# Half of the output projection in three float32r passes, and one product for the mean of the residual

## The chip, the core and the metric

The kernel runs on one core of a Trainium2 chip. The metric is device time in microseconds for one execution of the whole program. TensorE (PE) multiplies matrices, VectorE (DVE) and ScalarE (ACT) work elementwise, GpSimd (POOL) does small work and issues some transfers, and SyncE (SP) issues the weight transfers. Each engine runs its own instructions in order and waits on semaphores for the others.

## What is computed

It is one step of a decoder of two layers for 288 tokens (256 of a prompt, 32 of samples), model width 1024. Per layer:

```python
z = h @ p['w_in'][i]                       # 1024 -> 2048, split into four mixers A, B, C, D
...                                        # conv + LayerNorm (A), gMLP (B), short conv (C), pooling (D)
mix = jnp.concatenate([y_a, y_b, y_c, y_d], axis=-1) @ p['w_out'][i]
h = layer_norm(ALPHA * h + mix, p['ln_mix_g'][i], p['ln_mix_b'][i])
f = dense_swiglu(...) if i % 2 == 0 else moe_swiglu(...)      # moe: top 2 of 8 experts
h = layer_norm(ALPHA * h + f, p['ln_ffn_g'][i], p['ln_ffn_b'][i])
```

## The kernel before

Everything is held transposed: 128 channels on the partitions, 288 tokens along the free axis, so a row of 1024 channels is 8 blocks of 128x288. Weights come in 1 MB chunks (128x2048 float32) through a ring of six slots. SP issues the chunks in the order of the list `stream`: per layer eight of `w_in`, four of `w_out`, then the feed-forward's, and it waits for each slot until its last chunk is used up.

Nearly all products are taken in three float32r passes. For that a chunk is cut in two: ACT rounds it into `w_hi` (`cut` on ACT), DVE subtracts to get `w_lo` (`cut` on DVE), and the activations are cut likewise into `x_hi` (`cut_rows` on ACT) and `x_lo` (`cut_one` on DVE). `w_parts` on TensorE then runs hi·hi, hi·lo and lo·hi. There are three buffers for cut chunks (SPLIT = 3), and the cuts are numbered in order (`cut_no`).

The output projection is the exception. The chunks of `w_out` are listed in `whole`: they are used straight from the ring as full float32 products (`project`, L576). A layer has 8 output blocks d and 8 input blocks k, taken two at a time in four chunks j in the order `Y_ORDER` = 6, 7 (mixer D), 4, 5 (C), 2, 3 (B), 0, 1 (A). Mixer A comes last, since its 31-tap depthwise convolution is long: DVE does it as 62 instructions per layer (`taps`, L1204), put between everything else that it does in the mixer. TensorE's order at the end of a mixer is: chunk 0 and chunk 1 for seven of the output blocks (`EARLY`), with the mean of mixer A's LayerNorm (`ln_a`, L452) after the fifth block of chunk 1; chunk 2 with the variance sum (L462) and the spread of 1/std (L471) between; the eighth output block (`D_ORDER[7]`) for chunks 0 to 2; and chunk 3 for all eight blocks, each of which releases DVE's residual instruction (`residual`, L1063). The mean of the residual (L452 on `r`) is eight products by a constant matrix, one for each block, put between the projection's products two blocks behind.

What follows the mixer waits for this: the LayerNorm `mix`, then the dense feed-forward in layer 0 and routing and the experts in layer 1.

Of the kernel before, what the change touches and what calls it, by code (L numbers as in the profile page):

```python
# [35 lines left out]
MB = 2  # L36
# [79 lines left out]
def build(nc, t_in, t_out):  # L116
    ctx = ExitStack()
    with ctx:
# [64 lines left out]
        v_tok, at = part(work, at, TT, MB * P)  # L183
        assert at <= FB * TOKENS
# [81 lines left out]
        w_out_done, ramp_done, wide_done = sem("w_out_done"), sem("ramp_done"), sem("wide_done")  # L266
        proj_ready, r_ready = sem("proj_ready"), sem("r_ready")
# [42 lines left out]
        OUT_CHUNKS = [k // FPC for k in Y_ORDER[::FPC]]  # L310

        stream, whole = [], []
        proj_uses = 0
        for layer in range(DEPTH):
            for j, c in enumerate(Z_CHUNKS):
                stream.append((in_chunk(t_in["w_in"][layer], c), z_ready, 16 * layer + FPC * (j + 1)))
            for j, c in enumerate(OUT_CHUNKS):
                whole.append(len(stream))
                done = (w_out_done, 3 * layer + j + 1) if j < 3 else (proj_ready, KB * (proj_uses + 1))
                stream.append((down_rows(t_in["w_out"][layer], c), *done))  # L320
            proj_uses += 1
            if layer == 0:
                for g in range(GROUPS):
                    stream.append((in_chunk(t_in["w_ff_gate"][0], g), gate_ready, FPC * (g + 1)))
                    stream.append((in_chunk(t_in["w_ff_up"][0], g), up_ready, FPC * (g + 1)))
                for g in range(GROUPS):
                    done = (down_chunk, FPC * (g + 1)) if g < GROUPS - 1 else (proj_ready, 8 * proj_uses + 8)
                    stream.append((down_rows(t_in["w_ff_down"][0], g), *done))
                proj_uses += 1
# [3 lines left out]

        split = [c for c in range(START) if c not in whole]
# [40 lines left out]
        def in_cuts(stage):  # L375

            return KB * ["in", "mix0", "ffn0"].index(stage)
# [10 lines left out]
        def _(sp):  # L388
# [5 lines left out]
            for c, (src, _, _) in enumerate(stream):  # L394
                if c >= SLOTS and c - SLOTS in whole:
                    sp.wait_ge(stream[c - SLOTS][1], stream[c - SLOTS][2])
                elif c >= SLOTS:
                    sp.wait_ge(lo_done, cut_no(c - SLOTS) + 1)
# [5 lines left out]
            held = [p for p in range(SLOTS) if START + p - SLOTS in whole]  # L404
            sp.wait_ge(lo_done, CUT0)

            def load_item(i, expert):
                for p, (kind, g, half) in enumerate(item_chunks):
                    c = START + p
                    if p in held:  # L410
                        sp.wait_ge(stream[c - SLOTS][1], stream[c - SLOTS][2])
# [32 lines left out]
        def _(pe):  # L444
            mm = nc.tensor.matmul

            def ln_sums(name, x, sq, weights, ready):

                n, nb = LNS.index(name), LN_BLOCKS[name]
                for j, b in enumerate(D_ORDER if name[:3] == "mix" else range(nb)):  # L450
                    ready(j)
                    last = mm(bank[MEAN_BANK[name]][:, 0:TOKENS], weights[:, :], x[:, b, :], start=(j == 0),  # L452
                              stop=(j == nb - 1))
                    if name[:3] == "mix" and j < nb - 1:
                        yield
# [60 lines left out]
            def mixer(layer, c0):  # L516
# [65 lines left out]
                arrived(pe, c1)  # L582
                pe.wait_ge(y_d, MB * (layer + 1))
                for d in EARLY:
# [4 lines left out]
                    project(d, 0)  # L589
                arrived(pe, c1 + 1)  # L590
                for n, d in enumerate(EARLY):
                    project(d, 1)
                    if n == 4:
                        next(ln_a)
                arrived(pe, c1 + 2)
# [7 lines left out]
                for j in range(3):  # L603
# [209 lines left out]
        def _(act):  # L813
# [27 lines left out]
            def cut(c):  # L841
# [6 lines left out]
                if n >= SPLIT:  # L848
                    before_it = split[n - SPLIT]
                    act.wait_ge(stream[before_it][1], stream[before_it][2])  # L850
# [6 lines left out]
            def mixer(layer, c0):  # L857
# [20 lines left out]
                ln_gain(f"v{layer}", gv, vn, vec_at("ln_v_g", layer), vec_at("ln_v_b", layer))  # L878
                for b in range(MB):
                    act.wait_ge(mapped_d, 2 * layer + b + 1)  # L880
                    A(y[:, 6 + b, :], bank[4 + b][:, 0:TOKENS], ACT.Copy,
                      scale=v_at("pool_scale", layer, b)).then_inc(y_d, 1)
                act.wait_ge(v_turned, 2 * layer + 1)
# [129 lines left out]
        def _(dve):  # L1013
# [45 lines left out]
            def residual(use, order=range(KB)):  # L1059

                for n, d in enumerate(order):
# [3 lines left out]
                                           op1=ALU.add).then_inc(r_ready, 1)  # L1065

            def mixer(layer, c0):
# [152 lines left out]
                gated()  # L1220
                sample_prods()
# [4 lines left out]
                taps(16, 20)  # L1226
                gate_b()
                taps(20, TAPS_A)
# [26 lines left out]
            residual(0, D_ORDER)  # L1255
# [28 lines left out]
            residual(2, D_ORDER)  # L1284
# [362 lines left out]
```

## Time and profile before

| what | value |
|---|---|
| median of 3 runs | 1622.67 us (1622.17 to 1623.14) |
| the profiled execution | 1623.09 us, span 1621.3 us |
| busy, share of the span | PE 96%, DVE 74%, ACT 58%, POOL 4% |
| mixer of layer 0 / layer 1, from its first product to the centring of its residual | 35.70 to 137.55 us / 442.47 to 544.06 us |
| granted TensorE clock, mean | 0.98 |

The span is what lies between the first and the last instruction; 1.8 us lie around it. Busy shares are means over stages with different limits, so the two mixers are read by themselves.

### The profile page before, as it was taken

The numbers are of one execution on the slowest core, as the hardware profiler recorded it, in microseconds if no ns is written. First come the engines' busy times: TensorE is split into PE (matmuls) and PEld (weight loads), VectorE is DVE, ScalarE is ACT, GpSimd is POOL, SyncE is SP. The second block draws the span as 40 slices with busy tenths as digits, with TensorE's granted clock in tenths as the row PEclk, the third lists the DMA queues.
The fourth block names the chain that finished last, engine by engine and source line by source line (L and its number), as shares of the span: only waits on it lengthen the run. The fifth ranks groups of instructions, "written<-read, shape, count | busy, mean of one in ns | idle before, by whom it ended". The sixth has DMA issues, their size and how long they took to land.

```text
span 1621.3 us, 21881 instructions
## 1 busy us (share of the span) xinstructions
PE 1556.6 (96%) x8303; PEld 1347.6 (83%) x8303; DVE 1203.3 (74%) x1206; ACT 944.3 (58%) x793; POOL 60.6 (4%) x81
## 2 busy tenths in 40 slices
PE   4998999989899899999999999999999999999997
PEld 3977999989797587888888888888888888888886
DVE  3783444344668369888988888888888888898885
ACT  3422433334442357777767767777767767776773
POOL 3112000000011000000000000000000000000000
PEclk8999999999999979999999999999999999999999
DMA  9516455545432449989989989998998998998990
GB/s 289 149 31 192 156 169 169 163 135 171 130 89 57 156 145 361 365 302 363 379 309 348 377 313 356 364 361 314 366 360 313 366 368 299 363 379 291 367 359 30
DMA packets 207879, 428.70 MB, mean 264 GB/s; under 512 B 9169, under 2 KB 58257, under 8 KB 207825
## 3 DMA queue, kind: packets, MB, share of 16 engines
q1 hardware_dynamic: 202912, 424.67, 74.2%
q0 software_dynamic: 1984, 2.10, 0.8%
q10 hardware_dynamic: 2928, 1.18, 0.4%
q8 instruction: 37, 0.61, 0.2%
q14 instruction: 18, 0.14, 0.0%
HBM read 425.55 MB, written 2.37 MB: 264 GB/s over the span
## 4 chain that ended last, share of the span: by engine, by line
issue 67%; PE 26%; DVE 5%; DMA 1%; POOL 1%; ACT 0%; SPq 0%; ACTq 0%; POOLq 0%; DVEq 0%
PE bank L485 23%; DVE work L1204 2%; DMA ring<-in_w_in 1%; PE bank L576 1%; PE bank L452 1%; POOL rstd_tok L1502 1%; DVE r L1057 1%; PE bank L471 1%; PE bank L462 0%; DVE w_lo L1030 0%; DVE r L1102 0%; DVE work L1110 0%; ACT w_hi L851 0%; ACT h L903 0%; DVE work L1169 0%
## 5 line engine op out<-in xcount | busy, mean ns | idle before, releaser
L1449 DVE TENSOR_TENSOR w_lo<-ring,w_hi 128x2048 fp32r<-128x2048 f32 x320 | 732.0, 2290 | 102.3 <-ACT w_hi L982 101.3
L982 ACT ACTIVATE w_hi<-ring 128x2048 fp32r<-128x2048 f32 x320 | 613.8, 1918 | 176.0 <-PE bank L715 175.4
L715 PE MATMUL bank<-w_hi,x_hi 128*128 128x512 f32 x896 | 356.3, 398 | 1.5 <-issue 0.9
L715 PE MATMUL bank<-w_hi,x_lo 128*128 128x512 f32 x896 | 350.3, 391 | 0.0
L715 PE MATMUL bank<-w_lo,x_hi 128*128 128x512 f32 x896 | 349.5, 390 | 0.0
L485 PE MATMUL bank<-x_hi,w_hi 128*128 128x288 f32 x704 | 212.7, 302 | 10.7 <-DVE x_lo L1036 10.7
L485 PE MATMUL bank<-x_lo,w_hi 128*128 128x288 f32 x704 | 210.4, 299 | 0.0
L485 PE MATMUL bank<-x_hi,w_lo 128*128 128x288 f32 x704 | 209.8, 298 | 0.0
L715 PEld LDWEIGHTS bank<-w_hi,x_hi 128*128 128x128 f32 x896 | 169.0, 189 | 37.0 <-issue 2.7
L715 PEld LDWEIGHTS bank<-w_hi,x_lo 128*128 128x128 f32 x896 | 168.7, 188 | 36.2
L715 PEld LDWEIGHTS bank<-w_lo,x_hi 128*128 128x128 f32 x896 | 169.0, 189 | 33.2
L715 PE MATMUL bank<-w_hi,ad_hi 128*128 128x512 f32 x448 | 174.9, 390 | 0.1
L715 PE MATMUL bank<-w_hi,ad_lo 128*128 128x512 f32 x448 | 174.4, 389 | 0.0
L715 PE MATMUL bank<-w_lo,ad_hi 128*128 128x512 f32 x448 | 174.3, 389 | 0.0
L1030 DVE TENSOR_TENSOR w_lo<-ring,w_hi 128x2048 fp32r<-128x2048 f32 x60 | 137.2, 2287 | 46.5 <-ACT w_hi L851 46.5
L851 ACT ACTIVATE w_hi<-ring 128x2048 fp32r<-128x2048 f32 x60 | 114.2, 1908 | 81.6 <-PE bank L485 59.3
L485 PEld LDWEIGHTS bank<-x_hi,w_hi 128*128 128x128 f32 x704 | 134.9, 192 | 11.3 <-issue 10.9
L485 PEld LDWEIGHTS bank<-x_hi,w_lo 128*128 128x128 f32 x704 | 135.3, 192 | 0.0
L485 PEld LDWEIGHTS bank<-x_lo,w_hi 128*128 128x128 f32 x704 | 135.0, 192 | 0.2
L715 PEld LDWEIGHTS bank<-w_hi,ad_hi 128*128 128x128 f32 x448 | 84.1, 188 | 17.9 <-DVE w_lo L1449 0.6
L715 PEld LDWEIGHTS bank<-w_hi,ad_lo 128*128 128x128 f32 x448 | 84.1, 188 | 17.6
L715 PEld LDWEIGHTS bank<-w_lo,ad_hi 128*128 128x128 f32 x448 | 84.1, 188 | 17.1
(204 smaller groups left out, 1607.0 us busy)
## 6 DMA issues: line engine op xcount, KB each, us to landing
ring<-in_w_e_gate SPq DMA_DIRECT2D x112, 1024.0 KB, 7.1
ring<-in_w_e_up SPq DMA_DIRECT2D x112, 1024.0 KB, 7.1
ring<-in_w_e_down SPq DMA_DIRECT2D x112, 1024.0 KB, 6.7
ring<-in_w_in SPq DMA_DIRECT2D x16, 1024.0 KB, 9.0
ring<-in_w_ff_gate SPq DMA_DIRECT2D x14, 1024.0 KB, 5.1
ring<-in_w_ff_up SPq DMA_DIRECT2D x14, 1024.0 KB, 5.0
ring<-in_w_ff_down SPq DMA_DIRECT2D x14, 1024.0 KB, 5.0
ring<-in_w_out SPq DMA_DIRECT2D x8, 1024.0 KB, 7.9
```

Source lines behind the costliest of these rows:

```text
L452: last = mm(bank[MEAN_BANK[name]][:, 0:TOKENS], weights[:, :], x[:, b, :], start=(j == 0), stop=(j == nb - 1))
L471: last = mm(bank[7][:, t * P:t * P + rows], rstd_tok[0:rows, t:t + 1].broadcast_to([rows, P]), ident[0:rows, 0:rows], start=True, stop=True)
L485: ins = mm(out, w, x, start=(first and n == 0), stop=(last and n == 2), skip_group_check=True)
L576: last = mm(bank[(6 + d) % 8][:, 0:TOKENS], ring[c % SLOTS][:, at:at + P], y[:, k, :], start=(j == 0 and kk == 0), stop=(j == KB // FPC - ...
L715: ins = mm(out, x, w[slot][:, columns], start=(first and n == 0), stop=(last and n == 2), skip_group_check=True)
L851: A(w_hi[n % SPLIT][:, :], ring[c % SLOTS][:, :], ACT.Copy).then_inc(hi_done, 1)
L982: A(w_hi[(CUT0 + p) % SPLIT][:, :], ring[(START + p) % SLOTS][:, :], ACT.Copy).then_inc(hi_done, 1)
L1030: V.tensor_tensor(w_lo[n % SPLIT][:, :], ring[c % SLOTS][:, :], w_hi[n % SPLIT][:, :].bitcast(F32), ALU.subtract).then_inc(lo_done, 1)
L1057: V.tensor_tensor(x[:, b, :], x[:, b, :], bank[7][:, 0:TOKENS], ALU.mult).then_inc(ln_xn, 1)
L1204: V.scalar_tensor_tensor(out=out, in0=src, scalar=w, in1=out, op0=ALU.mult, op1=ALU.add).then_inc(conv_a, 1)
L1449: V.tensor_tensor(w_lo[(CUT0 + p) % SPLIT][:, :], ring[(START + p) % SLOTS][:, :], w_hi[(CUT0 + p) % SPLIT][:, :].bitcast(F32), ALU.subtra ...
L1502: G.tensor_tensor(rstd_tok[:, :], var_tok[:, :], minus_half[:, :], ALU.pow).then_inc(ln_rs, 1)
```

## The change

Chunks 0 and 1 of `w_out` in each layer (`OUT_CUT = 2`, mixers D and C) are cut like other chunks, by ACT and DVE, and so are the four blocks of `y` that go with them (into `x_hi` and `x_lo`, after all products of z have read these). For seven of the eight output blocks `project` then runs three float32r passes on them; the eighth block keeps full float32 products from the ring, and so do chunks 2 and 3. New semaphore `w_out_cut` says when a cut chunk of `w_out` is used up. `cut_no` now counts these chunks too, so two more cuts a layer stand in the numbering on which SP and the others wait. Two of DVE's taps of the convolution move behind `gate_b`. The eight products for the mean of the residual become one: DVE adds the eight blocks of `r` up into `r_sum` in `residual`, one addition behind each block but the first, and TensorE multiplies the sum once.

```diff
+        r_sum = sum_a[:, 0, 0:TOKENS]
...
+        OUT_CUT = 2
...
             for j, c in enumerate(OUT_CHUNKS):
-                whole.append(len(stream))
-                done = (w_out_done, 3 * layer + j + 1) if j < 3 else (proj_ready, KB * (proj_uses + 1))
-                stream.append((down_rows(t_in["w_out"][layer], c), *done))
+                held[len(stream)] = (w_out_done, 3 * layer + j + 1) if j < 3 else (proj_ready, KB * (proj_uses + 1))
+                cut_used = (w_out_cut, OUT_CUT * layer + j + 1) if j < OUT_CUT else None
+                stream.append((down_rows(t_in["w_out"][layer], c), cut_used))
...
+        whole = [c for c in range(START) if stream[c][1] is None]
...
 # TensorE, ln_sums
+                if name[:3] == "mix":
+                    pe.wait_ge(r_summed, KB * (name == "mix1") + KB)
+                    last = mm(bank[MEAN_BANK[name]][:, 0:TOKENS], weights[:, :], r_sum, start=True, stop=True)
...
 # TensorE, project
+                        if j < OUT_CUT and d != D_ORDER[7]:
+                            pe.wait_ge(in_lo_done, in_cuts(f"y{layer}") + j * FPC + kk + 1)
+                            last = w_parts(bank[(6 + d) % 8][:, 0:TOKENS], c, at, x_hi[:, k, :], x_lo[:, k, :],
+                                           j == 0 and kk == 0, False)
+                            continue
...
-                arrived(pe, c1)
+                pe.wait_ge(lo_done, cut_no(c1) + 1)
...
-                means = ln_sums(f"mix{layer}", r, sq_l, ones_model,
-                                lambda j: pe.wait_ge(r_ready, 2 * KB * layer + j + 1))
-                for n, d in enumerate(D_ORDER):
+                for d in D_ORDER:
                     project(d, 3).then_inc(proj_ready, 1)
-                    if n >= 2:
-                        next(means)
-                for _ in means:
-                    pass
+                large_ln(f"mix{layer}", None)
...
 # ScalarE, mixer
                 ln_gain(f"v{layer}", gv, vn, vec_at("ln_v_g", layer), vec_at("ln_v_b", layer))
+                cut(c0 + 8)
...
+                cut(c0 + 9)
+                act.wait_ge(z_ready, 16 * (layer + 1))
+                cut_rows(y, [6, 7])
+                act.wait_ge(z_dve, len(Z_BY_DVE) * (layer + 1))
+                cut_rows(y, [4, 5])
...
 # VectorE, residual
+                    if summed is not None and n:
+                        dve.wait_ge(r_ready, KB * use + n + 1)
+                        if n > 1:
+                            dve.wait_ge(r_summed, KB * summed + n)
+                        V.tensor_tensor(r_sum, r[:, order[0], :] if n == 1 else r_sum, r[:, d, :],
+                                        ALU.add).then_inc(r_summed, 2 if n == 1 else 1)
...
 # VectorE, mixer
                 gated()
+                cut(c0 + 8)
                 sample_prods()
...
                 gate_c()
-                taps(16, 20)
+                cut(c0 + 9)
+                for j in range(2 * OUT_CUT):
+                    cut_one(y, f"y{layer}", j, Y_ORDER[j])
+                taps(16, 18)
                 gate_b()
-                taps(20, TAPS_A)
+                taps(18, TAPS_A)
```

On VectorE, from the gate of mixer C to the centring of mixer A's LayerNorm (the last row), before:

```order
L1178 TENSOR_TENSOR ybuf<-bank,work 128x256 [waits conv_c,z_ready]
L1180 TENSOR_TENSOR ybuf<-bank,work 128x32
L1178 TENSOR_TENSOR ybuf<-bank,work 128x256 [waits conv_c,z_ready]
L1180 TENSOR_TENSOR ybuf<-bank,work 128x32
L1204 SCALAR_TENSOR_TENSOR work<-ext_a,vec,work 128x256 [waits conv_a] x8
L1188 TENSOR_TENSOR work<-bank,bs 128x288 [waits mixed_b,par_in]
L1188 TENSOR_TENSOR work<-bank,bs 128x288 [waits mixed_b]
L1191 TENSOR_TENSOR ybuf<-work 128x288 [waits b_sum] x2
L1204 SCALAR_TENSOR_TENSOR work<-ext_a,vec,work 128x256 [waits conv_a] x22
L1023 TENSOR_TENSOR work<-work,bank 128x288 [waits ln_mean]
```

and in the changed kernel, whose line numbers are some 16 to 22 higher (L1226 is the tap, L1046 a cut of a weight chunk, L1052 a cut of a block of `y`):

```order
L1200 TENSOR_TENSOR ybuf<-bank,work 128x256 [waits conv_c,z_ready]
L1202 TENSOR_TENSOR ybuf<-bank,work 128x32
L1200 TENSOR_TENSOR ybuf<-bank,work 128x256 [waits conv_c,z_ready]
L1202 TENSOR_TENSOR ybuf<-bank,work 128x32
L1046 TENSOR_TENSOR w_lo<-ring,w_hi 128x2048 [waits hi_done]
L1052 TENSOR_TENSOR x_lo<-ybuf,x_hi 128x288 [waits in_hi_done] x4
L1226 SCALAR_TENSOR_TENSOR work<-ext_a,vec,work 128x256 [waits conv_a] x4
L1210 TENSOR_TENSOR work<-bank,bs 128x288 [waits mixed_b,par_in]
L1210 TENSOR_TENSOR work<-bank,bs 128x288 [waits mixed_b]
L1213 TENSOR_TENSOR ybuf<-work 128x288 [waits b_sum] x2
L1226 SCALAR_TENSOR_TENSOR work<-ext_a,vec,work 128x256 [waits conv_a] x26
L1039 TENSOR_TENSOR work<-work,bank 128x288 [waits ln_mean]
```

One cut of 128x2048 and four of 128x288 stand in front of the remaining taps, and so in front of the centring; another cut of 128x2048 stands ahead of this piece, right behind the last write of `ext_c`.

On TensorE, at the first product of the output projection, before:

```order
L564 MATMUL bank<-ws_s,work 64x32
L576 MATMUL bank<-ybuf,ring 128x288 [waits y_d,ring_in2]
L576 MATMUL bank<-ybuf,ring 128x288 x5
L576 MATMUL bank<-ybuf,ring 128x288 [waits z_dve]
L576 MATMUL bank<-ybuf,ring 128x288 x3
L576 MATMUL bank<-ybuf,ring 128x288 [waits y_b]
L576 MATMUL bank<-ybuf,ring 128x288 x3
```

and in the changed kernel:

```order
L572 MATMUL bank<-ws_s,work 64x32
L493 MATMUL bank<-x_hi,w_hi 128x288 [waits in_lo_done,y_d,lo_done]
L493 MATMUL bank<-x_lo,w_hi 128x288
L493 MATMUL bank<-x_hi,w_lo 128x288
L493 MATMUL bank<-x_hi,w_hi 128x288 [waits in_lo_done]
L493 MATMUL bank<-x_lo,w_hi 128x288
```

The first product waited for mixer D's blocks (`y_d`) and the chunk in the ring; now it waits for the cut chunk (`lo_done`) and the cut block of `y` (`in_lo_done`), which DVE makes in the piece above.

At the end of the projection, on TensorE (L452 and L459 are the mean, L462 and L470 the variance), before and then in the changed kernel:

```order
L576 MATMUL bank<-ybuf,ring 128x288 x2
L452 MATMUL bank<-r,ones_model 128x288 [waits r_ready]
L576 MATMUL bank<-ybuf,ring 128x288 x2
L452 MATMUL bank<-r,ones_model 128x288 [waits r_ready] x3
L462 MATMUL bank<-ybuf,ones_model 128x288 [waits ln_sq] x8
```

```order
L589 MATMUL bank<-ybuf,ring 128x288 [waits ln_xn]
L589 MATMUL bank<-ybuf,ring 128x288 x5
L589 MATMUL bank<-ybuf,ring 128x288 [waits ln_out,ring_in5]
L589 MATMUL bank<-ybuf,ring 128x288 x15
L459 MATMUL bank<-work,ones_model 128x288 [waits r_summed]
L470 MATMUL bank<-ybuf,ones_model 128x288 [waits ln_sq] x8
```

On VectorE at the same place, from the scaling of mixer A's LayerNorm to the residual (L1063, L1079) and its centring (L1023), before and then in the changed kernel:

```order
L1057 TENSOR_TENSOR work<-work,bank 128x288 [waits ln_spread]
L1057 TENSOR_TENSOR work<-work,bank 128x288
L1063 SCALAR_TENSOR_TENSOR r<-h,bank 128x288 [waits proj_ready] x8
L1023 TENSOR_TENSOR r<-r,bank 128x288 [waits ln_mean]
L1023 TENSOR_TENSOR r<-r,bank 128x288 x7
```

```order
L1073 TENSOR_TENSOR work<-work,bank 128x288 [waits ln_spread]
L1073 TENSOR_TENSOR work<-work,bank 128x288
L1079 SCALAR_TENSOR_TENSOR r<-h,bank 128x288 [waits proj_ready] x2
L1086 TENSOR_TENSOR work<-r 128x288 [waits r_ready]
L1079 SCALAR_TENSOR_TENSOR r<-h,bank 128x288 [waits proj_ready]
L1086 TENSOR_TENSOR work<-work,r 128x288 [waits r_summed,r_ready]
```

The means leave TensorE's loop, and each residual instruction but the first is followed by an addition on DVE that waits for it.

## Rows read from the trace of the kernel before

**Rows 1.** The page, part 1: engine, busy us (share of the span), instructions.
```profile
PE 1556.6 (96%) x8303; PEld 1347.6 (83%) x8303; DVE 1203.3 (74%) x1206; ACT 944.3 (58%) x793; POOL 60.6 (4%) x81
```

**Rows 2.** Chain that ended last, 62 to 150 us: start us, us, what.
```profile
72.08 6.39 PE bank L485 x48
...
85.88 0.42 DVE ext_c L1090
...
101.28 8.72 DVE work L1204 x22
...
110.05 1.24 PE bank L452 x4
111.29 2.91 PE bank L576 x12
...
115.90 2.86 POOL rstd_tok L1502
```

**Rows 3.** Windows, VectorE alone: us, busy (instructions), PEclk, DMA share, GB/s.
```profile
86.30:110.00 23.70, 23.69 (x62) 1.00 0.16 42
```

**Rows 4.** Timeline of VectorE, layer 0: start us, us, instruction [idle before <-releaser].
```profile
72.66 1.02 DVE L1122 TENSOR_TENSOR work<-ext_d 128x844 f32<-128x844 f32 x1
73.72 0.60 DVE L1125 TENSOR_TENSOR work<-work 128x420 f32<-128x420 f32 x1
...
77.65 2.28 DVE L1030 TENSOR_TENSOR w_lo<-ring,w_hi 128x2048 fp32r<-128x2048 f32 x1
79.85 0.81 DVE L1057 TENSOR_TENSOR work<-work,bank 128x288 f32<-128x288 f32 x2
...
85.88 0.42 DVE L1090 TENSOR_TENSOR ext_c<-bank,work 128x256 f32<-128x256 f32 x1 [2.40 <-PE bank L485]
...
126.88 0.46 DVE L1063 SCALAR_TENSOR_TENSOR r<-h,bank 128x288 f32<-128x288 f32 x1 [6.17 <-PE bank L576]
...
136.10 0.45 DVE L1063 SCALAR_TENSOR_TENSOR r<-h,bank 128x288 f32<-128x288 f32 x1 [1.00 <-PE bank L576]
137.55 3.00 DVE L1023 TENSOR_TENSOR r<-r,bank 128x288 f32<-128x288 f32 x8 [1.00 <-PE bank L452]
...
148.31 1.24 DVE L1036 TENSOR_TENSOR x_lo<-h,x_hi 128x288 fp32r<-128x288 f32 x3
```

**Rows 5.** Timeline of TensorE, layer 0; a full-float32 product shows as two rows.
```profile
97.02 11.91 PE L576 MATMUL bank<-ybuf,ring 128*128 128x288 f32 x48
110.05 1.24 PE L452 MATMUL bank<-work,ones_mix 128*128 128x288 f32 x4 [1.13 <-DVE work L1204]
...
119.79 9.00 PE L576 MATMUL bank<-ybuf,ring 128*128 128x288 f32 x36
...
138.53 4.15 PE L462 MATMUL bank<-ybuf,ones_model 128*128 128x288 f32 x16 [1.02 <-ACT ybuf L823]
```

**Rows 6.** Timeline of TensorE, layer 1: mean of mixer A's LayerNorm.
```profile
516.56 1.24 PE L452 MATMUL bank<-work,ones_mix 128*128 128x288 f32 x4 [1.12 <-DVE work L1204]
```

**Rows 7.** Timeline of ScalarE, layer 0.
```profile
80.33 1.15 ACT L828 ACTIVATE work<-work,vec 128x288 f32<-128x288 f32 x2 [1.41 <-DVE work L1057]
86.36 0.99 ACT L881 ACTIVATE ybuf<-bank,vec 128x288 f32<-128x288 f32 x2 [4.88 <-PE bank L540]
...
111.81 0.81 ACT L823 ACTIVATE work<-work 128x288 f32<-128x288 f32 x2 [19.96 <-DVE work L1023]
```

**Rows 8.** Timeline of TensorE at the start of the dense down projection.
```profile
335.16 0.58 PE L485 MATMUL bank<-ad_hi,w_hi 128*128 128x288 f32 x1 [4.84 <-DVE ad_lo L1273]
```

**Rows 9.** Windows, TensorE alone: us, busy (instructions), granted clock, DMA share, GB/s.
```profile
334.00:334.50 0.50, 0.00 (x0) 0.89 0.63 254
335.00:341.00 6.00, 5.84 (x24) 0.50 0.53 178
```

**Rows 10.** Timeline of SyncE's queue, layer 1.
```profile
487.18 1.09 SPq L424 DMA_DIRECT2D ring<-in_w_e_gate  x2
```

**Rows 11.** Timeline of ScalarE, layer 1.
```profile
506.83 1.91 ACT L851 ACTIVATE w_hi<-ring 128x2048 fp32r<-128x2048 f32 x1 [7.68 <-DMA ring<-in_w_e_gate]
```

**Rows 12.** The page, part 6: transfers, count, KB each, median us to landing.
```profile
ring<-in_w_e_gate SPq DMA_DIRECT2D x112, 1024.0 KB, 7.1
```

More of the change, by code:

```diff
@@ L375, in in_cuts @@
         def in_cuts(stage):
-            return KB * ["in", "mix0", "ffn0"].index(stage)
+            at = 0
+            for name, blocks in (("in", KB), ("y0", 2 * OUT_CUT), ("mix0", KB), ("ffn0", KB), ("y1", 2 * OUT_CUT)):
+                if name == stage:
+                    return at
+                at += blocks
+            raise KeyError(stage)
         D_ORDER = [0, 6, 7, 4, 5, 2, 3, 1]
@@ L393, in _ @@
             sp.dma_start(cst[:, :], t_in["cst"]).then_inc(cst_in, 16)
-            for c, (src, _, _) in enumerate(stream):
-                if c >= SLOTS and c - SLOTS in whole:
-                    sp.wait_ge(stream[c - SLOTS][1], stream[c - SLOTS][2])
+            for c, (src, _) in enumerate(stream):
+                if c >= SLOTS and c - SLOTS in held:
+                    sp.wait_ge(*held[c - SLOTS])
                 elif c >= SLOTS:
@@ L402, in _ @@
             names = {"gate": "w_e_gate", "up": "w_e_up", "down": "w_e_down"}
-            held = [p for p in range(SLOTS) if START + p - SLOTS in whole]
             sp.wait_ge(lo_done, CUT0)
@@ L409, in load_item @@
                     c = START + p
-                    if p in held:
-                        sp.wait_ge(stream[c - SLOTS][1], stream[c - SLOTS][2])
+                    if c - SLOTS in held:
+                        sp.wait_ge(*held[c - SLOTS])
                     sp.wait_ge(lo_done, i * CPI + CUT0 + p - SLOTS + 1)
@@ L449, in ln_sums @@
                 n, nb = LNS.index(name), LN_BLOCKS[name]
[L450 to L455, printed above, removed]
+                if name[:3] == "mix":
+                    pe.wait_ge(r_summed, KB * (name == "mix1") + KB)
+                    last = mm(bank[MEAN_BANK[name]][:, 0:TOKENS], weights[:, :], r_sum, start=True, stop=True)
+                for b in range(nb if name[:3] != "mix" else 0):
+                    ready(b)
+                    last = mm(bank[MEAN_BANK[name]][:, 0:TOKENS], weights[:, :], x[:, b, :], start=(b == 0),
+                              stop=(b == nb - 1))
                 last.then_inc(ln_mean, 1)
@@ L588, in mixer @@
                         pe.wait_ge(y_b, MB * (layer + 1))
-                    project(d, 0)
-                arrived(pe, c1 + 1)
+                    last = project(d, 0)
+                last.then_inc(w_out_cut, 1)
+                pe.wait_ge(lo_done, cut_no(c1 + 1) + 1)
                 for n, d in enumerate(EARLY):
-                    project(d, 1)
+                    last = project(d, 1)
                     if n == 4:
                         next(ln_a)
+                last.then_inc(w_out_cut, 1)
                 arrived(pe, c1 + 2)
@@ L882, in mixer @@
                       scale=v_at("pool_scale", layer, b)).then_inc(y_d, 1)
+                act.wait_ge(y_d, MB * (layer + 1))
                 act.wait_ge(v_turned, 2 * layer + 1)
@@ L1057, in ln_scale, with residual @@
                     V.tensor_tensor(x[:, b, :], x[:, b, :], bank[7][:, 0:TOKENS], ALU.mult).then_inc(ln_xn, 1)
-            def residual(use, order=range(KB)):
+            def residual(use, order=range(KB), summed=None):
                 for n, d in enumerate(order):
@@ L1254, in _ @@
             mixer(0, 0)
-            residual(0, D_ORDER)
+            residual(0, D_ORDER, 0)
             ln_centre("mix0", r)
@@ L1283, in _ @@
             mixer(1, DOWN_AT + GROUPS)
-            residual(2, D_ORDER)
+            residual(2, D_ORDER, 1)
             ln_centre("mix1", r)
```

17 lines of the change are left out of this document (8 added, 9 removed).

## The prediction

> **What bounds the kernel now.** The page first: TensorE is busy for 96% of the span [rows 1], which says little about the mixers, where waits are short but decide. So the second view is the chain of work that ended last, followed through layer 0's mixer [rows 2]. The reader is to see that it changes engine there. Ahead of 85.88 us it is TensorE's float32r passes (48 in 6.39 us, 0.133 us each). From there it is VectorE, through to the end of the last 22 taps at 110.0, and only then TensorE again, with the mean of mixer A's LayerNorm at 110.05. The third view, windows on VectorE, confirms it: between 86.3 and 110.0 it is busy for 23.69 of 23.70 us [rows 3]. Nothing in that stretch waits for TensorE; VectorE's last wait is the 2.40 us before 85.88 [rows 4]. The fourth view is TensorE's timeline [rows 5]: it runs the first part of the projection from 97.02 (24 full-float32 products in the row of 48), then waits 1.13 us for VectorE's last tap. So at this place VectorE is the later of the two by 1.13 us. From there on TensorE's own work sets the pace up to the centring at 137.55. Layer 1 has the same picture 406.51 us later (mean at 516.56 for 110.05, wait 1.12) [rows 6].
>
> **What is added on VectorE, and where.** Per layer, ahead of the end of the taps: two cuts of a 128x2048 chunk and four cuts of a 128x288 block. A cut chunk takes 79.85 - 77.65 = 2.20 us from start to start; three blocks take 1.24, so 0.39 each without the tail [rows 4]. Together 4.40 + 1.56 = 5.96 us. The first cut stands behind the second write of `ext_c`, so behind the 2.40 us wait and not in it. All six therefore lie in the stretch without a gap, and the last tap ends at 110.0 + 5.96 = 116.0 instead of 110.0. Moving two taps changes their order, not their number.
>
> ScalarE's share (two cut chunks, four blocks) costs nothing: the first chunk goes into its 4.88 us wait before 86.36, the rest into the 19.96 us before 111.81 [rows 7]. If that cover were gone, the two chunks would cost about what they cost VectorE.
>
> **What TensorE does meanwhile.** Its first projection product now needs the second cut chunk's successor on VectorE, the first cut block of `y`. Before, the mixer-C gate ended some 4.7 us ahead of the last 22 taps at 101.28: eight taps at 8.72/22 = 0.40 us and four 128x288 instructions at 3.00/8 = 0.375 us stand between [rows 2, 4]. That is 96.6. In the changed kernel add two cuts and one block: 96.6 + 4.40 + 0.39 = 101.4. TensorE, free at about 97.1, waits 4.4 us. Then seven output blocks of chunk 0 are 42 passes of 0.133 us, 5.6 us, and five of chunk 1 are 30 passes, 4.0 us. It reaches the mean at 111.1 and waits until 116.0, another 4.9 us. So the shorter first part of the projection (28 float32r triples at 0.40 instead of products at 0.485, 2.4 us) mostly turns into waiting. What counts of it are the two blocks behind the mean: four products at 2.91/6 = 0.485 us (1.94 us) become twelve passes (1.60 us), a gain of 0.34 us [rows 2].
>
> **The end of the projection.** Before, chunk 3 starts twelve products into the row at 119.79, at 119.79 + 12 x 0.485 = 125.61 [rows 5]. The loop and its eight means are 24 products, to 137.25, and centring starts 0.30 us later, at 137.55. The same 0.30 separates the first block's products (126.58) from its residual instruction at 126.88 [rows 4]. Without the means the last block is done at 125.61 + 16 x 0.485 = 133.37, its residual instruction starts at 133.67, and then come 0.45 for it, 0.04 for the wait of VectorE on itself (1.02 us from 72.66 end at 73.68, and the dependent instruction starts at 73.72), 0.45 for the addition, 0.05 to TensorE (tap ends 110.00, mean starts 110.05), 0.485 for the one product and 0.30: 135.45 [rows 2, 4]. That is 2.10 us earlier. A residual with its addition takes 0.45 + 0.04 + 0.45 = 0.94 us at most and a block's two products 0.97, so VectorE keeps up; were each pair 0.2 us longer, the lag at the end would be 1.3 us.
>
> **The sum without the clock.** 5.96 - 0.34 - 2.10 = +3.5 us per layer, +7.0 us for both. Behind the centring everything waits on it, so the shift goes on to the end.
>
> **The clock.** The two new waits are of a size that the trace shows to matter. Behind a wait of 4.84 us the first pass took 0.58 us [rows 8]; the granted clock had fallen from 1.0 to 0.5 near 334.4, about 4.1 us after the last pass, and stayed at 1.2 GHz until 341 [rows 9]: 24 passes in 5.84 us, which at 0.133 us would have taken 3.2, so 2.6 us lost. Inside the mixer the products behind the 1.13 us wait run at the 0.485 us of those ahead of it, so there it did not fall [rows 2]. The new waits of 4.4 and 4.9 us are near the 4.84. A fall in the first one costs nothing, as its 2.6 us come out of the second wait. A fall in the second lands on the path, behind the mean. Its price is between 0 and about 2.9 us per layer (5.84 us at half the rate, all full-float32 products). But a fall in the first shortens the second to some 2.3 us and makes a second fall less likely. I take 1.2 us per layer, about one such fall in two layers: +2.4 us.
>
> The Trainium skill, "TensorE: Matmul & The Clock Gate", section "HAM oscillation — how this bites in real kernels", has a rule that speaks against the change: waiting between bursts of products puts the array back to its half clock, so that every burst begins slow. The trace agrees for the 4.84 us wait [rows 8]; by the rule both layers would pay, and the time is that of the third rival below.
>
> **Sum.** 7.0 + 2.4 = +9.4 us on the profiled execution's 1623.09 (span 1621.3 and 1.8 around it) gives 1632.5. That execution is 0.4 us above the median of the runs, 1622.67, so I forecast 1632.1.
>
> **Rivals.**
> - *VectorE's additions are hidden* (the other side). If the cuts found gaps on VectorE, only the gains would be left, 2 x 2.44 = 4.9 us: 1617.8. It decides at 2.4 us: if VectorE comes to its last tap less than that later per layer, the change gains. For it speaks the 2.40 us wait before 85.88, which could hold a cut; against it, that the cut stands behind it in the order and that the rest is full to 0.01 us [rows 3]. 5%.
> - *No fall of the clock on the path*: +7.0, 1629.7. For it: the first wait of each layer pays nothing, and its fall would shorten the second; against: both second waits are as long as the one of 4.84 us. 22%.
> - *A fall on the path in both layers*: +7.0 + 2 x 2.9, 1635.5. 17%.
> - *The experts' first chunks come late.* SyncE waits for the last cut ahead of the experts before it issues them. That is now the cut of the second chunk of `w_out` in layer 1, done near 101.0 + 406.5 = 507.5, where before they went out at 487.18 [rows 10]. ScalarE cuts them before the squares of mixer A's LayerNorm, wanted at 111.81 + 5.96 + 406.51 = 524.3. Before, the second was taken at 506.83, after 7.68 us of waiting and 18.6 us behind its issue [rows 11]. As slow again, it would be cut by about 529.1, 4.8 us late: 1636.9. Against it: the median of such a transfer is 7.1 us [rows 12], and so it would be there at 516. 7%.
>
> **How the numbers follow.** The forecast with some fall of the clock, 1631 to 1634, has 42%. Slower by over 0.2% (3.2 us, about what a measurement of this kernel can tell from no change) hold this one, the three rivals on that side and 3% for unseen waits: 91%. Hidden additions are the 5% faster. 4% are for VectorE's load being half hidden, within 0.2%. The range goes from 1628, a little below the case without the clock, to 1637.5, above the late chunks.
>
> **What would show it.** Right: the first projection pass at about 101.5 us, after a wait of 4.4 us for a block of `y` cut by VectorE; the mean of mixer A's LayerNorm near 116.0, after a wait of 2 to 5 us for the last tap; no wait on VectorE between 86.3 and 116; one mean product at the end of the loop and centring near 141 to 142 us in layer 0; granted clocks of 0.5 behind one of the waits; the experts' first transfers near 507 us. Wrong: the last tap of layer 0 ending before 113 us, residual additions that fall behind TensorE's blocks by over 1 us, or a second wait of VectorE or ScalarE in layer 1 for a ring slot.

## The result, and the profile after

| | before | changed |
|---|---|---|
| median of 5 runs | 1622.67 us (1622.17 to 1623.16) | 1632.01 us (1628.79 to 1633.68) |
| profiled execution (span) | 1623.09 us (1621.3) | 1632.89 us (1631.1) |
| 2nd write of `ext_c` to the end of the taps, layer 0 / 1 | 24.12 / 24.11 us | 29.63 / 29.63 us |
| 2nd write of `ext_c` to the centring, layer 0 / 1 | 51.67 / 51.67 us | 56.35 / 57.52 us |

The changed kernel is slower: ratio 1.0056 [1.0041, 1.0071]. The forecast was 1632.1. The second write of `ext_c` is the one behind VectorE's 2.40 us wait. From it to the last tap VectorE now takes 5.51 us longer in layer 0 and 5.52 in layer 1. Where a time of "the mixers" is given below, it is the stretch of the table's last row. VectorE's rows for layer 1, before (its centring is at 544.06) and then in the changed kernel:

```profile
492.39 0.42 DVE L1090 TENSOR_TENSOR ext_c<-bank,work 128x256 f32<-128x256 f32 x1 [2.41 <-PE bank L485]
```

```profile
496.34 0.42 DVE L1112 TENSOR_TENSOR ext_c<-bank,work 128x256 f32<-128x256 f32 x1 [2.41 <-PE bank L493]
...
553.86 3.00 DVE L1039 TENSOR_TENSOR r<-r,bank 128x288 f32<-128x288 f32 x8 [0.84 <-PE bank L459]
```

Busy times alone tell little again. In the page's first part VectorE has 17 us more and TensorE 3.5 us less:

```profile
PE 1553.1 (95%) x8331; PEld 1349.6 (83%) x8331; DVE 1220.4 (75%) x1232; ACT 954.7 (59%) x805; POOL 60.6 (4%) x81
```

The chain that ended last, in the changed kernel, answers to [rows 2]:

```profile
78.85 6.60 PE bank L493 x48
...
85.47 0.42 DVE ext_c L1112
...
86.00 2.20 DVE w_lo L1046
...
98.09 2.20 DVE w_lo L1046
100.29 1.47 DVE x_lo L1052 x4
...
104.81 10.30 DVE work L1226 x26
...
115.15 1.98 PE bank L462 x4
117.14 2.45 PE bank L493 x12
```

Both cuts and the four cut blocks now lie on the chain, between `ext_c` and the last tap. Behind it stands something that was not there before: TensorE's mean takes 1.98 us for 1.24, and twelve float32r passes take 2.45 us, which is 0.204 each and not 0.133. TensorE's timeline in layer 0, and the mean and the variance product of layer 1 as its last rows, show the two waits (answers to [rows 5, 6]):

```profile
96.39 0.30 PE L572 MATMUL bank<-ws_s,work 32*64 32x32 f32 x2
100.80 0.58 PE L493 MATMUL bank<-x_hi,w_hi 128*128 128x288 f32 x1 [4.12 <-DVE x_lo L1052]
...
115.15 1.98 PE L462 MATMUL bank<-work,ones_mix 128*128 128x288 f32 x4 [2.53 <-DVE work L1226]
...
120.39 1.13 PE L470 MATMUL bank<-work,ones_mix 128*128 128x288 f32 x4
...
141.03 0.75 PE L459 MATMUL bank<-work,ones_model 128*128 128x288 f32 x2 [1.04 <-DVE work L1086]
142.80 5.82 PE L470 MATMUL bank<-ybuf,ones_model 128*128 128x288 f32 x16 [1.02 <-ACT ybuf L833]
...
526.02 2.29 PE L462 MATMUL bank<-work,ones_mix 128*128 128x288 f32 x4 [3.10 <-DVE work L1226]
...
532.42 1.13 PE L470 MATMUL bank<-work,ones_mix 128*128 128x288 f32 x4
```

And the windows on TensorE (us, busy, granted clock, DMA share, GB/s) show what the waits did to its clock:

```profile
96.70:98.40 1.70, 0.00 (x0) 1.00 0.00 0
98.40:100.80 2.40, 0.00 (x0) 0.51 0.00 0
100.80:105.10 4.30, 4.30 (x18) 0.50 0.03 4
105.30:113.10 7.80, 7.33 (x55) 1.00 0.00 1
...
115.15:115.50 0.35, 0.35 (x2) 1.00 0.00 0
115.50:118.80 3.30, 3.30 (x12) 0.50 0.00 0
...
525.40:531.80 6.40, 5.78 (x18) 0.50 0.00 0
```

In layer 0 the granted clock fell to 0.5 (1.2 GHz) in the first wait, came back to 1.0 (2.4 GHz) near 105.2, and fell again at 115.5, behind the second wait. Layer 1 has two falls too, at other moments: at about 511.4, when its first wait was nearly over, and at about 525.1, inside its second wait. The first fall is used up by the second wait. The second lies on the path: from the mean to the variance product it is 5.24 us in layer 0 and 6.40 in layer 1. At full clock it would be 3.64: the 3.98 of before (110.05 to 114.03) less the 0.34 of the two blocks behind the mean. So the clock costs 1.6 and 2.8 us there.

VectorE's timeline at the end of the projection, and the centring [rows 4]:

```profile
134.21 0.45 DVE L1079 SCALAR_TENSOR_TENSOR r<-h,bank 128x288 f32<-128x288 f32 x1 [0.52 <-PE bank L589]
134.76 0.46 DVE L1086 TENSOR_TENSOR work<-r 128x288 f32<-128x288 f32 x1
...
140.03 0.45 DVE L1079 SCALAR_TENSOR_TENSOR r<-h,bank 128x288 f32<-128x288 f32 x1
...
141.82 3.00 DVE L1039 TENSOR_TENSOR r<-r,bank 128x288 f32<-128x288 f32 x8 [0.84 <-PE bank L459]
```

The eight residual instructions stand 0.97 us apart, TensorE's pace, with an addition behind each but the first, and the centring starts 1.79 us after the last of them.

**The whole difference, of the profiled executions.** The two mixers take 4.68 and 5.85 us more, the way to layer 0's `ext_c` 0.41 less (85.47 for 85.88), the stretch from layer 0's centring to layer 1's second `ext_c` 0.32 less (354.52 for 354.84), and all behind layer 1's centring the same (1077.24 both times): +9.8, as the spans say.

### The profile page after: what moved, and what is told of

It is laid out like the page before. It is cut to its first block, busy times and chain, and to the rows that moved or that the text cites. A ratio compares the mean times of both kernels' runs of the same rounds, so it can differ in the third digit from the quotient of the medians.

```text
span 1631.1 us, 22001 instructions
## 1 busy us (share of the span) xinstructions
PE 1553.1 (95%) x8331; PEld 1349.6 (83%) x8331; DVE 1220.4 (75%) x1232; ACT 954.7 (59%) x805; POOL 60.6 (4%) x81
## 4 chain that ended last, share of the span: by engine, by line
issue 66%; PE 25%; DVE 5%; DMA 1%; POOL 1%; ACT 0%; SPq 0%; ACTq 0%; POOLq 0%; DVEq 0%
PE bank L493 23%; DVE work L1226 2%; DMA ring<-in_w_in 1%; PE bank L589 1%; DVE w_lo L1046 1%; PE bank L462 1%; POOL rstd_tok L1528 1%; DVE r L1073 1%; PE bank L479 1%; PE bank L470 0%; DVE r L1124 0%; DVE work L1132 0%; DVE x_lo L1052 0%; ACT w_hi L860 0%; ACT h L919 0%
## 5 line engine op out<-in xcount | busy, mean ns | idle before, releaser
L1475 DVE TENSOR_TENSOR w_lo<-ring,w_hi 128x2048 fp32r<-128x2048 f32 x320 | 731.9, 2289 | 102.4 <-ACT w_hi L998 101.4
L998 ACT ACTIVATE w_hi<-ring 128x2048 fp32r<-128x2048 f32 x320 | 613.8, 1918 | 175.9 <-PE bank L725 175.3
L493 PE MATMUL bank<-x_hi,w_hi 128*128 128x288 f32 x760 | 232.7, 306 | 18.9 <-DVE x_lo L1052 18.9
L493 PE MATMUL bank<-x_lo,w_hi 128*128 128x288 f32 x760 | 229.3, 302 | 0.0
L493 PE MATMUL bank<-x_hi,w_lo 128*128 128x288 f32 x760 | 228.3, 300 | 0.0
L1046 DVE TENSOR_TENSOR w_lo<-ring,w_hi 128x2048 fp32r<-128x2048 f32 x64 | 146.4, 2287 | 46.9 <-ACT w_hi L860 46.9
L860 ACT ACTIVATE w_hi<-ring 128x2048 fp32r<-128x2048 f32 x64 | 121.8, 1908 | 86.8 <-PE bank L493 67.6
L493 PEld LDWEIGHTS bank<-x_hi,w_hi 128*128 128x128 f32 x760 | 147.7, 194 | 19.9 <-issue 10.9
L493 PEld LDWEIGHTS bank<-x_lo,w_hi 128*128 128x128 f32 x760 | 147.8, 194 | 0.5
L493 PEld LDWEIGHTS bank<-x_hi,w_lo 128*128 128x128 f32 x760 | 148.0, 195 | 0.0
```

What stands on the lines that cost most here:

```text
L493: ins = mm(out, w, x, start=(first and n == 0), stop=(last and n == 2), skip_group_check=True)
L860: A(w_hi[n % SPLIT][:, :], ring[c % SLOTS][:, :], ACT.Copy).then_inc(hi_done, 1)
L998: A(w_hi[(CUT0 + p) % SPLIT][:, :], ring[(START + p) % SLOTS][:, :], ACT.Copy).then_inc(hi_done, 1)
L1046: V.tensor_tensor(w_lo[n % SPLIT][:, :], ring[c % SLOTS][:, :], w_hi[n % SPLIT][:, :].bitcast(F32), ALU.subtract).then_inc(lo_done, 1)
L1475: V.tensor_tensor(w_lo[(CUT0 + p) % SPLIT][:, :], ring[(START + p) % SLOTS][:, :], w_hi[(CUT0 + p) % SPLIT][:, :].bitcast(F32), ALU.subtra ...
```

## The experiments

The runs of before beside them had medians of 1622.22 (the first four, on one chip) and 1622.30 us (the other four, on another). None leaves out part of the computation; where work is added, the text says what.

**1. One product for the mean, no cuts.** `OUT_CUT = 0` in the changed kernel, with the waits, the cuts and the order of the taps as before:

```diff
-        OUT_CUT = 2
+        OUT_CUT = 0
...
-                cut(c0 + 9)
-                for j in range(2 * OUT_CUT):
-                    cut_one(y, f"y{layer}", j, Y_ORDER[j])
-                taps(16, 18)
+                taps(16, 20)
```

> The kernel before with the one mean product and VectorE's additions alone, no chunk of w_out cut. My theory (the additions fit between TensorE's blocks and the centring comes 2.10 us earlier per layer): 1622.7 - 4.2 = 1618.5 us, up to 1.7 us more for a layer whose variance products fall to the half clock behind the single mean product, as in layer 0 of the changed kernel. Rival (the chain of additions costs what the products save): 1622.7.

Measured: 1615.55 us (1614.97 to 1617.79), ratio 0.9961 [0.9949, 0.9974]. This half of the change is a gain. The mixers take 49.58 and 49.59 us, 2.09 and 2.08 less than before, where 2.10 was worked out. That is 4.2 of the 6.7 us between the medians. The profiled execution is the slowest of the five, 5.3 us below that of before. Of the rest it shows 1.2 us behind layer 1's centring (1076.0 for 1077.24), where the stretches at a granted clock of 0.5 come to 20.5 us in the routing, and to 23.9 in the profile of before. Where the other 1.4 us lie is open.

**2. The cuts alone.** The changed kernel with the eight means back on TensorE and no additions on VectorE:

```diff
-            residual(0, D_ORDER, 0)
+            residual(0, D_ORDER)
...
-                for d in D_ORDER:
+                for n, d in enumerate(D_ORDER):
                     project(d, 3).then_inc(proj_ready, 1)
-                large_ln(f"mix{layer}", None)
+                    if n >= 2:
+                        next(means)
+                for _ in means:
+                    pass
```

> The changed kernel with the eight mean products back and no additions on VectorE. My theory (the cuts cost, the one mean product gains 2.10 us a layer): 1632.0 + 4.2 = 1636.2 us. Rival (the additions are part of the loss): 1632 or less.

Measured: 1636.25 us (1635.14 to 1636.84), ratio 1.0086 [1.0073, 1.0099]. As expected. The mixers take 58.45 and 58.48 us. So the cuts are the loss, 13.6 us in the two mixers and 14.0 by the medians, and the mean gives a part of it back.

**3. The first cut into VectorE's wait.** In the changed kernel the cut of the first `w_out` chunk moves from behind the second write of `ext_c` to between the two writes:

```diff
                         n = 12 + b
+                        if b:
+                            cut(c0 + 8)
                         dve.wait_ge(z_ready, 16 * layer + n + 1)
...
                 gated()
-                cut(c0 + 8)
```

> The changed kernel with VectorE's cut of the first w_out chunk moved ahead of the second write of ext_c, into the wait of 2.41 us there. My theory (what VectorE does between that wait and its last tap decides): 2.20 us less per layer, 1632.0 - 4.4 = 1627.6 us, and the last tap of layer 0 near 112.9 us. Rival (TensorE's three-pass products and their waits decide): 1632.

Measured: 1628.99 us (1622.25 to 1631.04, 7 runs), ratio 1.0038 [1.0024, 1.0051]. The cut does fill the wait, but the taps end only 1.83 us earlier, 27.80 us after `ext_c`, and not 2.20. VectorE's timeline in this kernel:

```profile
83.16 2.28 DVE L1046 TENSOR_TENSOR w_lo<-ring,w_hi 128x2048 fp32r<-128x2048 f32 x1
85.64 0.42 DVE L1114 TENSOR_TENSOR ext_c<-bank,work 128x256 f32<-128x256 f32 x1 [0.21 <-PE bank L493]
...
88.70 1.02 DVE L1190 TENSOR_SCALAR work<-ext_c,vec 128x304 f32<-128x304 f32 x2
```

The wait of 2.40 us is down to 0.21. The two 128x304 multiplies, in the changed kernel:

```profile
90.73 0.66 DVE L1188 TENSOR_SCALAR work<-ext_c,vec 128x304 f32<-128x304 f32 x2
91.31 1.87 DVE L1191 SCALAR_TENSOR_TENSOR work<-ext_c,vec,work 128x304 f32<-128x304 f32 x4
```

They take 0.58 us there (90.73 to 91.31), and 0.94 here, as before the change (0.95). What differs in the rows beside them is GpSimd, which issues the stores of `conv_c` from 1.1 us behind the start of the second `ext_c` on. The last of its rows, before and then in the changed kernel:

```profile
88.80 1.01 POOL L1544 DMA_DIRECT2D out_conv_c_s<-ext_c  x1
```

```profile
88.39 1.01 POOL L1570 DMA_DIRECT2D out_conv_c_s<-ext_c  x1
```

Before, the multiplies start at 88.93, inside this row; in the changed kernel the cut puts them 1.3 us behind its end (89.40). That GpSimd is the cause was not tried.

The mixers take 55.68 us in layer 0 and 52.92 in layer 1, 0.67 and 4.60 less than in the changed kernel. The two layers differ by the clock. TensorE's second wait is 3.11 us in layer 0 and 1.90 in layer 1, and behind it, in windows of this kernel:

```profile
113.50:118.50 5.00, 5.00 (x17) 0.50 0.00 0
523.70:528.00 4.30, 4.23 (x23) 1.00 0.01 4
```

From the mean to the variance product it is 6.40 us in layer 0 and 3.64 in layer 1, which is the 3.64 worked out above for full clock. So one execution has the stretch with the fall on the path and without it.

**4. Products that fill TensorE's waits.** In the changed kernel, eight constant products into a bank that is free are added ahead of the first pass and as many ahead of mixer A's mean:

```diff
                 EARLY = D_ORDER[:7]
+                for _ in range(8):
+                    mm(bank[7][:, 0:TOKENS], ones_model[:, :], bs[:, layer, 0, :], start=True, stop=True)
...
                     if n == 4:
+                        for _ in range(8):
+                            mm(bank[7][:, 0:TOKENS], ones_model[:, :], bs[:, layer, 0, :], start=True, stop=True)
                         next(ln_a)
```

> The changed kernel with eight products of constants (3.9 us) put into each of TensorE's two waits in a mixer, into a bank that the LayerNorm mean overwrites; the waits end when they did. My theory (the half clock behind the second wait lies on the path, 1.6 us in layer 0 and 2.8 us in layer 1 of the profiled execution): granted clock 1.0 from the first projection product to the variance, 1632.0 - 4.4 = 1627.6 us, and a smaller spread of the runs. Rival (VectorE alone sets the loss, the slow products are hidden): 1632.

Measured: 1630.46 us (1628.11 to 1630.77), ratio 1.0052 [1.0039, 1.0065]. In the profile the mechanism shows clean. TensorE over both mixers, in windows of this kernel:

```profile
86.00:147.00 61.00, 55.96 (x300) 1.00 0.34 105
496.00:556.00 60.00, 55.19 (x295) 1.00 0.39 131
```

and the same windows in the changed kernel:

```profile
86.00:147.00 61.00, 51.56 (x262) 0.89 0.32 99
496.00:556.00 60.00, 49.98 (x262) 0.91 0.33 101
```

The clock stays at 1.0; the mixers take 54.77 and 54.79 us, 1.6 and 2.7 less than in the changed kernel, with the taps' stretch the same (29.64). The profiled execution is 1628.11, 4.8 below that of the changed kernel. The median is only 1.6 lower, where 4.4 was expected, and the intervals of the two ratios overlap. The mean granted clock was 0.980 or 0.981 in all five runs, and 0.975 or 0.976 in all five of the changed kernel. The other four runs have no profile, so where the rest of their time went is open; the gain in the mixers is shown, that of the program is not.

**5. One chunk cut instead of two.** `OUT_CUT = 1`, with the second chunk's cut, waits and blocks of `y` taken out:

```diff
-        OUT_CUT = 2
+        OUT_CUT = 1
...
-                pe.wait_ge(lo_done, cut_no(c1 + 1) + 1)
+                arrived(pe, c1 + 1)
...
-                cut(c0 + 9)
                 for j in range(2 * OUT_CUT):
```

> The changed kernel with one chunk of w_out cut in place of two (OUT_CUT = 1), and so two blocks of y. My theory: VectorE's last tap comes 2.20 - 0.36 + 0.74 = 2.6 us later than before in place of 5.5, the end of the projection keeps its 2.1 us, so +0.5 us a layer and some clock loss behind the waits: 1623 to 1627 us. Rival (a cut of any size loses by the wait that it opens on TensorE): near the changed kernel's 1632.

Measured: 1623.74 us (1621.68 to 1625.31, 10 runs), ratio 1.0008 [0.9999, 1.0018]. The taps end 2.57 us later than before (26.69 after `ext_c`), and the mixers take 0.49 and 0.50 us more. TensorE's timeline:

```profile
98.98 0.51 PE L493 MATMUL bank<-x_hi,w_hi 128*128 128x288 f32 x1 [1.92 <-DVE x_lo L1048]
112.60 1.24 PE L462 MATMUL bank<-work,ones_mix 128*128 128x288 f32 x4 [1.42 <-DVE work L1222]
```

and its clock in windows in the first wait, behind the first and behind the second:

```profile
98.00:99.00 1.00, 0.02 (x1) 1.00 0.00 0
99.25:102.25 3.00, 3.00 (x14) 0.50 0.06 5
112.00:118.00 6.00, 5.40 (x22) 1.00 0.00 0
```

The clock was at 1.0 through the first wait and fell right behind it, until about 102.4; the passes there start 0.24 us apart and not 0.133. The second wait took that up, and behind it the clock stayed at 1.0. Layer 1 has the same (0.5 from about 505.2 to 508.6, then a second wait of 1.66 us). So half of the cuts costs half of VectorE's addition and nothing of the clock on the path, and the mean's 2.1 us nearly pays for it. By the runs this kernel can't be told from before.

**6. The mean, and taps in VectorE's wait.** Experiment 1 with six of the tap instructions that stood behind `gated()` put between the two writes of `ext_c`:

```diff
+                        if b:
+                            taps(14, 17)
                         dve.wait_ge(z_ready, 16 * layer + n + 1)
...
-                taps(14, 16)
                 gate_c()
-                taps(16, 20)
+                taps(17, 20)
```

> The kernel with the one mean product alone, and three taps for both blocks (six instructions, 2.4 us) moved into VectorE's wait of 2.41 us ahead of the second write of ext_c. My theory: VectorE's last tap comes 2.4 us earlier, TensorE's wait of 1.12 us for it goes, and nothing more is gained, since TensorE is then the later one: 1615.6 - 2.2 = 1613.3 us, last tap of layer 0 near 107.7 us. Rival (VectorE stays the later one to the end of the mixer): 1615.6 - 4.8 = 1610.8.

Measured: 1614.64 us (1614.39 to 1616.65), ratio 0.9953 [0.9939, 0.9967]. It is the lowest median here, though the interval overlaps that of experiment 1. VectorE's timeline:

```profile
83.43 2.45 DVE L1219 SCALAR_TENSOR_TENSOR work<-ext_a,vec,work 128x256 f32<-128x256 f32 x6
85.92 0.42 DVE L1105 TENSOR_TENSOR ext_c<-bank,work 128x256 f32<-128x256 f32 x1
```

and TensorE's:

```profile
108.80 1.13 PE L462 MATMUL bank<-work,ones_mix 128*128 128x288 f32 x4
```

Both waits are gone, the 2.40 us of VectorE and TensorE's 1.1 us ahead of the mean. The mixers take 48.19 and 48.20 us, 1.39 less than in experiment 1; the medians differ by 0.9. VectorE's last tap now ends at 107.66, 1.1 us ahead of the mean, so TensorE is the later of the two at this place.

**7. Filling the waits around the single mean.** Experiment 6 with two constant products ahead of the mean of the residual and two behind it:

```diff
                 if name[:3] == "mix":
+                    layer = int(name[3])
+                    pe.wait_ge(r_ready, 2 * KB * layer + 1)
+                    for _ in range(2):
+                        mm(bank[6][:, 0:TOKENS], ones_model[:, :], bs[:, layer, 0, :], start=True, stop=True)
...
                 last.then_inc(ln_mean, 1)
+                if name[:3] == "mix":
+                    for _ in range(2):
+                        mm(bank[7][:, 0:TOKENS], ones_model[:, :], bs[:, layer, 0, :], start=True, stop=True)
```

> As e6_mean_taps_in_wait, with two products of constants ahead of the one mean product and two behind it (0.97 us each pair, in waits of 1.04 and 1.02 us), into banks that are overwritten. If the half clock that some layers' variance products ran at (5.84 us for 4.15) comes from those two waits: variance products at 4.15 us in both layers, 0 to 1.7 us less per layer than e6 by the median, about 1612, and a smaller spread. Rival (the clock there has nothing to do with these waits): the same as e6.

Measured: 1615.08 us (1613.95 to 1615.40), ratio 0.9953 [0.9940, 0.9967]: no difference to experiment 6. The variance takes 4.15 us in both layers of its profile, but it does so in that of experiment 6 too, so nothing follows on the clock there.

**8. The cuts done and not used.** Before, with all cuts of the change on ScalarE and VectorE added; TensorE keeps its full float32 products and its eight means, and waits for each cut ahead of the chunk's last early block, so that the slots come free no sooner.

```diff
+                    if d == EARLY[-1]:
+                        pe.wait_ge(lo_done, cut_no(c1) + 1)
...
                 gated()
+                cut(c0 + 8)
...
                 gate_c()
-                taps(16, 20)
+                cut(c0 + 9)
+                for j in range(2 * OUT_CUT):
+                    cut_one(y, f"y{layer}", j, Y_ORDER[j])
+                taps(16, 18)
```

> The kernel before with the cuts of the two w_out chunks and the four blocks of y done by ScalarE and VectorE as in the changed kernel, but not used: all products of the projection stay full float32 from the ring, and the eight means stay. My theory (VectorE's time in front of its last tap is the loss): +5.5 us a layer, 1622.2 + 11 = 1633.2, and a half clock behind the one wait of 6.6 us per layer, 2 to 2.9 us each, so 1637 to 1639 us, a little above the run with the cuts alone (1636.3). Rival (the three-pass products and their waits on TensorE are the loss): 1622 to 1626.

Measured: 1631.33 us (1630.35 to 1631.99), ratio 1.0053 [1.0038, 1.0069]. It is below the 1637 to 1639 that was expected, and also below the 1633.2 without a fall of the clock, and well above the rival's 1626. The mixers take 57.20 us each, 5.53 more than before, which is what VectorE's additions put on the taps (29.65 us from `ext_c` to the last one), and nothing else. VectorE's timeline in layer 0:

```profile
85.79 0.42 DVE L1120 TENSOR_TENSOR ext_c<-bank,work 128x256 f32<-128x256 f32 x1 [2.40 <-PE bank L492]
...
105.06 10.38 DVE L1234 SCALAR_TENSOR_TENSOR work<-ext_a,vec,work 128x256 f32<-128x256 f32 x26
...
142.99 3.00 DVE L1047 TENSOR_TENSOR r<-r,bank 128x288 f32<-128x288 f32 x8 [1.00 <-PE bank L459]
```

TensorE's timeline:

```profile
105.19 8.75 PE L588 MATMUL bank<-ybuf,ring 128*128 128x288 f32 x28 [3.14 <-DVE ybuf L1221]
115.49 1.24 PE L459 MATMUL bank<-work,ones_mix 128*128 128x288 f32 x4 [1.55 <-DVE work L1234]
```

and windows on it:

```profile
102.00:106.00 4.00, 0.86 (x4) 1.00 0.00 0
106.50:108.50 2.00, 2.00 (x6) 0.50 0.00 0
```

Without the float32r passes TensorE's spare time splits into another pair of waits. The clock fell behind the first, and the 1.55 us wait ahead of the mean took that up. The mixers put 11.1 us on the span, and the span is 8.4 longer; 1.4 of the difference lie between the mixers (353.43 for 354.84) and 1.2 behind them (1076.08 for 1077.24). That the float32r products themselves are the loss is refuted: here there are none, and VectorE's 5.53 us stand on the path all the same.

## Why the prediction was right

**VectorE's additions, 5.96 us per layer.** The mechanism was right, and it is the loss: VectorE is busy without a gap from the second `ext_c` to the last tap, and experiment 8, which adds those instructions and leaves TensorE's products as before, moves the mixers by 5.53. The size was 0.44 too high. The two cuts took the 2.20 each of the estimate; the four blocks took 1.47 and not 1.56; and the two 128x304 multiplies became 0.37 shorter. 4.40 + 1.47 - 0.37 = 5.50.

**ScalarE's share at nothing.** Right: its first cut of `w_out` starts at 80.98 and its 4.88 us wait shrinks to 3.07, still a wait.

**What TensorE does meanwhile.** The first pass came at 100.80 (101.4 forecast) after 4.12 us (4.4). The mean came at 115.15 (116.0), after 2.53 us in layer 0 and 3.10 in layer 1; the 4.9 forecast was without a fall of the clock, and the text put it at 2.3 with one.

**The end of the projection.** -2.10 was forecast; the stretch from the read of mixer A's variance to the centring shrank by 2.09, and experiment 1 has -2.09 and -2.08 by themselves. The 0.34 behind the mean shows in experiment 4 at full clock (mixer A's taps to the read of its variance, 4.87 for 5.20).

**The clock, +2.4.** This is the step that was mis-sized. The clock fell in or right behind both waits of both layers, and not about once on the path in two layers; the text held a second fall behind a first for less likely, and it came both times. This is the condition of the rival "in both layers", at a lower price: 1.6 and 2.8 us, 4.4 together, and not 2.9 each. TensorE worked at 0.5 behind the second wait for some 3.3 us in layer 0 and 5.8 in layer 1; the price of 2.9 us had taken 5.84 for both. The Trainium skill, "TensorE: Matmul & The Clock Gate", section "HAM oscillation — how this bites in real kernels", tells of a kernel that waits between its bursts of products, and there every burst started at the lower clock. The traces agree for the four waits of 2.53 us and more in the changed kernel, but for the first 0.35 us behind layer 0's second one, and for the two of 1.92 us in experiment 5 (in layer 0 it fell some 0.1 us after the first pass began); behind those of 1.42 and 1.66 us there and of 1.90 us in experiment 3 the clock stayed at 1.0.

**A step that was missing.** Behind the single mean of layer 0 the clock fell a third time. Before, the eight means stood among the projection's products, and TensorE was busy up to the centring; now it waits 1.04 us, does one product, and waits 1.02. The sixteen rows of variance then took 5.82 us for 4.15, and from the centring to the scaling it is 9.51 us for 7.84. The 1.67 us were paid. What hid them is that the rest of the way to layer 1's `ext_c` was 1.99 us shorter than before (345.01 for 347.00); the stretches at 0.5 come to 13.6 us on it, and to 20.5 in the profile of before. The prediction had neither, and that they cancel is luck. The fall came in layer 0 of experiment 1 and in layer 1 of experiment 5 too, and in neither layer of experiments 3, 4, 6 and 7.

**The sum.** Without the clock, 2 x (5.52 - 0.34 - 2.10) = 6.2 us was measured for 7.0; with the clock 10.5; less 0.7 outside the mixers, 9.8. The forecast had 9.4. That it is so near is partly luck, since its errors have opposite signs: 0.9 too much on VectorE, 2.0 too little on the clock, and the 0.7 outside the mixers left out.

**The other rivals.** Hidden additions: no, by the chain. No fall of the clock on the path: no, by the windows. Late experts' chunks: their issue did move, from 487.18 to 511.89 (507.5 forecast; the prediction let layer 1 follow layer 0 after 406.51 us, and with layer 0's own loss it was 410.87). ScalarE took the second at 520.79 after a wait of 0.71 us, and the squares that it was feared for start at 528.84, after a wait for VectorE's centring:

```profile
528.84 0.81 ACT L833 ACTIVATE work<-work 128x288 f32<-128x288 f32 x2 [6.13 <-DVE work L1039]
```

**What stays open.** Runs of one kernel differ by up to 9 us (experiment 3), where runs of before lie within 2.2. In the profiles the time at a granted clock of 0.5 outside the mixers differs by several microseconds from kernel to kernel, which may be a part of it, but only one execution of each kernel has a profile, so the cause is not shown. The mean clock of each run does not settle it: four runs of experiment 3 have the same 0.978 and lie between 1622.25 and 1629.30 us. What a version gains in the mixers is better known than what it gains in the program.

## What to carry to other kernels

A shorter piece of TensorE's work is worth nothing ahead of a place where another engine's stretch without a gap ends later; count what the change puts into that stretch, then look for a wait just ahead of it that work can move into (here 2.40 us, which six taps filled). A wait made on TensorE can have a second price, the clock behind it, which is paid on the path only if no other wait takes it up. Read the two halves of such a change apart: one product for the mean was a gain of 0.4% that the cuts hid.

## What the runs showed of the hardware that was not expected

- The granted clock can change late, and not at a fixed point of a wait. Ahead of the changed kernel's first wait TensorE did small products with weights of 128x64 and 32x64 (24 rows, 93.38 to 96.7, in layer 0). In layer 0 the clock fell 1.7 us into this wait of 4.12 us; in layer 1, with the same products ahead and the same wait, some 3.9 us into it. Behind layer 0's second wait the mean began at 1.0, and the fall came 0.35 us after its start. In experiment 8 it was at 1.0 through a whole wait of 3.14 us and at 0.50 behind it, with products running.
- A 128x304 multiply of VectorE takes 0.29 us from start to start, and 0.47 while GpSimd issues transfers (before, experiments 1, 3 and 6, all with the multiplies inside GpSimd's rows, against the changed kernel, 5 and 8). A cut of a chunk on VectorE was no longer beside these rows than without them (2.20 us from start to start at 86.00 and at 98.09 in the changed kernel). The Trainium skill, "SBUF — State Buffer", section "SBUF: two separate sides", describes a port pair that VectorE and GpSimd share and that one instruction holds whole; the rows of the multiplies agree in direction, those of the cuts show nothing of it. That it is this port was not tried.
